# A relative-bias table in the first stage of a decoder layer: 128 computed rows per head, or one row copied in DRAM

**Profiler page.** One profiled execution on the slowest core, in us unless ns is written; L12 is line 12 of the kernel. 1 busy time (PEld: TensorE's weight loads), 2 busy tenths in 40 slices (PEclk: granted clock), 3 DMA queues, 4 the chain that ended last, 5 costly groups with the idle time before them and its releaser, 6 DMA issues.

```text
span 3972.2 us, 42993 instructions
## 1 busy us (share of the span) xinstructions
PE 3251.7 (82%) x12854; PEld 1540.7 (39%) x12854; DVE 2497.7 (63%) x6184; ACT 1195.4 (30%) x3455; POOL 1510.3 (38%) x1330
## 2 busy tenths in 40 slices
PE   7799988888694887788878888778887888788876
PEld 6444656665341333333333333333333333333332
DVE  2111246665375877767777777677777777778975
ACT  2110025555101333323333332333233323333332
POOL 0000004555101454445445444444444444444343
PEclk9899989999796999999999999999999999999999
DMA  9502138898427999999999999999999999999997
GB/s 380 192 33 47 48 131 263 290 318 297 172 91 291 421 422 420 421 421 421 415 414 419 410 415 419 416 418 418 414 412 421 416 414 410 421 414 418 413 409 310
DMA packets 282444, 1359.63 MB, mean 342 GB/s; under 512 B 38177, under 2 KB 59506, under 8 KB 147056
## 3 DMA queue, kind: packets, MB, share of 16 engines
q0 software_dynamic: 171648, 1170.53, 72.4%
q1 hardware_dynamic: 76420, 138.36, 10.0%
q10 hardware_dynamic: 34156, 48.13, 3.5%
HBM read 1327.55 MB, written 29.35 MB: 342 GB/s over the span
## 4 chain that ended last, share of the span: by engine, by line
DMA 42%; PE 12%; DVE 8%; issue 3%; POOL 2%; ACT 2%; ACTq 0%; POOLq 0%; DVEq 0%
DMA sb_ring<-in_uv,sb_experts 42%; PE psum L1673 11%; DVE sb_ring L1859 5%; POOL sb_ring L1636 2%; ACT sb_diag L1733 1%; PE psum L1660 1%; ACT sb_expert_w L1727 1%; ACT sb_gelu L1724 1%; DVE sb_si L1767 0%; DMA sb_iota<-in_const_iota 0%; DVE sb_eab L1782 0%; DVE sb_sv L1762 0%; DVE sb_ci L1767 0%; DVE sb_hot L1780 0%; DVE sb_bn L1876 0%
## 5 line engine op out<-in xcount | busy, mean ns | idle before, releaser
L1673 PE MATMUL psum<-sb_ring,sb_diag 128*128 128x512 f32 x4224 | 1976.6, 612 | 513.5 <-ACT sb_diag L1733 513.0
L1636 POOL DMA_INDIRECT sb_ring<-in_uv,sb_experts x1056 | 1264.3, 1197 | 1506.1 <-PE psum L1673 1247.4
L1859 DVE CUSTOM_DVE_ANT_0 sb_ring<-sb_ring,sb_h 128x1024 f32<-128x1024 f32 x1056 | 1288.9, 1226 | 675.1 <-DMA sb_ring<-in_uv,sb_experts 638.1
L1673 PEld LDWEIGHTS psum<-sb_ring,sb_diag 128*128 128x128 f32 x4224 | 784.8, 193 | 1681.1 <-ACT sb_diag L1733 849.6
L1724 ACT ACTIVATE sb_gelu<-sb_dots 128x2 f32<-128x2 f32 x528 | 107.3, 203 | 1792.9 <-DVE sb_dots L1859 1792.9
L923 POOL DMA_INDIRECT sb_v_pages<-in_cache_v,sb_v_row_of x240 | 229.7, 957 | 439.0 <-PE psum L950 217.3
L1733 ACT ACTIVATE sb_diag<-sb_ident,sb_expert_w 128x128 f32<-128x128 f32 x1024 | 355.2, 394 | 16.8
L1660 PE MATMUL psum<-sb_merged_pq,sb_h2T 128*128 128x512 f32 x576 | 272.2, 597 | 11.1 <-ACTq L91 11.1
L1727 ACT ACTIVATE sb_expert_w<-sb_gelu,sb_gates 128x1 f32<-128x1 f32 x1056 | 253.3, 286 | 17.4
L648 PE MATMUL psum<-sb_hT,sb_w_bcu 128*128 128x352 f32 x576 | 173.3, 464 | 8.2 <-PEq L65 8.2
L1660 PEld LDWEIGHTS psum<-sb_merged_pq,sb_h2T 128*128 128x128 f32 x576 | 110.3, 192 | 150.5 <-issue 138.9
(11 more groups left out here) (226 smaller groups left out, 2577.3 us busy)
## 6 DMA issues: line engine op xcount, KB each, us to landing
sb_low<-in_cache_k SPq DMA_DIRECT2D x256, 256.0 KB, 3.0
sb_w_ada<-in_w_ada SPq DMA_DIRECT2D x12, 2048.0 KB
sb_ring<-in_uv,sb_experts POOLq DMA_INDIRECT x1056, 16.9
sb_w_pq<-in_w_pq ACTq DMA_DIRECT2D x4, 2048.0 KB, 27.1
merged_scratch<-sb_merged ACTq DMA_DIRECT2D x8, 1024.0 KB
sb_merged_pq<-merged_scratch SPq DMA_DIRECT2D x4, 2048.0 KB
sb_w_bcu<-in_w_in SPq DMA_DIRECT2D x12, 512.0 KB, 7.0
sb_h<-h_scratch SPq DMA_DIRECT2D x9, 512.0 KB, 7.8
```

The costliest lines, as they stand in the source:

```text
L1636: pool.indirect_dma_start(ring[:, slot, :], None, uv, bass.IndirectOffsetOnAxis(ap=e_all[:, t, k + s:k + s + 1], axis=0))\
L1673: ins = nc.tensor.matmul(psum[:, 2 * (t % 2) + n, :], diag[:, q % CHAINS, s, :], ring[:, slot, D + n * BANK:D + (n + 1) * BANK], start=(k ...
L1859: nc.vector.tensor_tensor_reduce(ring[:, slot, 0:D], ring[:, slot, 0:D], h[:, t % 2, :], 1.0, 0.0, ALU.mult, ALU.add, dots[:, q % CHAINS, ...
```

**Old kernel.**

| what | value |
|---|---|
| median of 3 runs | 3972.68 us (3972.47 to 3973.9) |
| the profiled execution: its own time | 3974.03 us |
| its span in the trace | 3972.2 us |
| TensorE (PE) busy | 3251.7 us, 82% |
| VectorE (DVE) busy | 2497.7 us, 63% |
| ScalarE (ACT) busy | 1195.4 us, 30% |
| GpSimd (POOL) busy | 1510.3 us, 38% |
| memory traffic, mean over the span | 342 GB/s |
| share of DMA engines busy, 0 to 20, 20 to 40, 40 to 60 us | 0.93, 1.05, 1.04 |
| the same, 60 to 80, 80 to 100, 100 to 120, 120 to 140 us | 1.06, 1.06, 0.94, 0.68 |
| table matmuls (line 284), 24 | 5.17 us, 17.42 us long |
| table evictions (line 366), 4 | 1491 ns each |

**Computes.**

```python
shift1, scale1, gate1, shift2, scale2, gate2 = split(silu(c) @ w_ada + b_ada, 6)
...
s = einsum('bqhmd,bkhmd->bmhqk', q, k) * (ATT_HEAD_DIM ** -0.5)
dist = q_pos[:, None] - k_pos[None, :]
bias = rel_bias[_t5_bucket(dist)]              # 32 buckets, 4 heads
s = where(dist >= 0, s + bias, -inf)
...
q = (hb @ w_pq).reshape(PEER_BLOCK, PEER_HEADS, 2, PEER_HALF)
s = einsum('thpd,hpnd->thpn', q, sub_keys)
```

**Patch.** TensorE multiplies once, with the bias of all four heads as four columns, so that the result has four rows, one for each head. VectorE copies them from PSUM to SBUF once. ScalarE stores these four rows to a new scratch tensor in DRAM, waits until they have landed, and then issues four copies from DRAM to DRAM, each of which writes one row 128 times into the table of its head. The operand of 128 repeated columns and its copy are gone.

```diff
+        row_dram = nc.dram_tensor("bias_row_scratch", (H, TOEP), F32, kind="Internal").ap()
...
-        relw = sbuf(st, "rel_wide", [BUCKETS + 1, H, P])
         hot = sbuf(st, "onehot", [BUCKETS + 1, TOEP])
-        bias_rows = sbuf(st, "bias_rows", [P, H, TOEP])
+        bias_row = sbuf(st, "bias_row", [H, TOEP])
...
 # ScalarE
+                act.wait_ge(T["bias_copied"], 1)
+                act.dma_start(row_dram, bias_row[:]).then_inc(T["bias_row_stored"], 16)
+                act.wait_ge(T["bias_row_stored"], 16)
                 for h in range(H):
-                    act.wait_ge(T["bias_copied"], h + 1)
-                    act.dma_start(toep_dram[h], bias_rows[:, h, :]).then_inc(T["bias_stored"], 16)
+                    act.dma_start(toep_dram[h], row_dram[h:h + 1, :].to_broadcast([P, TOEP])).then_inc(T["bias_stored"], 16)
...
 # TensorE
-                pe.wait_ge(T["rel_wide"], 1)
-                for h in range(H):
-                    if h >= 2:
-                        pe.wait_ge(T["bias_copied"], h - 1)
-                    for n, (a, width) in enumerate(cuts):
-                        ins = nc.tensor.matmul(psum[:, BIAS[h % 2] + n, 0:width], relw[:, h, :], hot[:, a:a + width],
-                                               start=True, stop=True)
-                    ins.then_inc(T["bias_psum"], 1)
+                pe.wait_ge(T["rel_ready"], 1)
+                for n, (a, width) in enumerate(cuts):
+                    ins = nc.tensor.matmul(psum[0:H, 3 + n, 0:width], rel[:], hot[:, a:a + width], start=True, stop=True)
+                ins.then_inc(T["bias_psum"], 1)
...
-                pe.wait_ge(T["bias_copied"], H)
+                pe.wait_ge(T["bias_copied"], 1)
...
 # VectorE
-                step(nc.vector.tensor_copy(relw[:], over(rel[:], P)))
-                step.tell(T["rel_wide"])
-                for h in range(H):
-                    dve.wait_ge(T["bias_psum"], h + 1)
-                    f = psum[:, BIAS[h % 2]:BIAS[h % 2] + 3, :].rearrange("p b n -> p (b n)")[:, 0:TOEP]
-                    step(nc.vector.tensor_copy(bias_rows[:, h, :], f))
-                    step.tell(T["bias_copied"])
+                step.tell(T["rel_ready"])
+                dve.wait_ge(T["bias_psum"], 1)
+                step(nc.vector.tensor_copy(bias_row[:], psum[0:H, 3:6, :].rearrange("p b n -> p (b n)")[:, 0:TOEP]))
+                step.tell(T["bias_copied"])
```

More of the change, by code:

```diff
@@ L130, in build @@
         eps = sbuf(top, "eps", [P, 1])
-        tensors = dict(nc=nc, A=A, sem=sem, sbuf=sbuf, psum=psum, toep_dram=toep_dram, x1_dram=x1_dram,
+        tensors = dict(nc=nc, A=A, sem=sem, sbuf=sbuf, psum=psum, toep_dram=toep_dram, row_dram=row_dram, x1_dram=x1_dram,
                        h2_dram=h2_dram, m_dram=m_dram, mod_dram=mod_dram, ident=ident, ones=ones, lam=lam, eps=eps)
@@ L167, in build, with condition @@
         peer(**tensors)
-def condition(nc, A, sem, sbuf, psum, mod_dram, toep_dram, m_dram, ident, ones, modT, lam, eps, **_):
+def condition(nc, A, sem, sbuf, psum, mod_dram, toep_dram, row_dram, m_dram, ident, ones, modT, lam, eps, **_):
     NBLK, SL = 2 * 6, 3
@@ L192, in condition @@
         T = {n: sem("cd_" + n) for n in
-             ("rel_land rel_wide bias_psum bias_copied bias_stored consts silu cT_psum cT_sbuf sub_land sub_psum sub_copied "
+             ("rel_land rel_ready bias_row_stored bias_psum bias_copied bias_stored consts silu cT_psum cT_sbuf sub_land sub_psum sub_copied "
               "wqT_psum wqT_ready m_psum m_copied mod_copied mod_stored modT_psum lam_arg lam_exp lam_row lam_bc "
@@ L200, in condition @@
         cuts = [(a, min(BANK, TOEP - a)) for a in range(0, TOEP, BANK)]
-        BIAS = (0, 3)
         TURNED = (7, 0, 1, 2)
```

**Forecast.** The DMA engines set the pace in the first 120 us, with the critical path starting at ScalarE. A wait of +9.5 us less 1 us won back gave +8.5 us, so 3981 us, range 3975 to 3986.

**After the run.** Run time stayed within half a per cent, up by 0.23%.

The changed kernel takes 3978.64 us (median of 20 runs, 3970.7 to 3987.16), the kernel before, run beside it, 3969.39 us (20 runs, 3964.27 to 3973.9): 9.25 us more. The ratio is 1.0023, with a 95% interval of 1.0016 to 1.0029. The profiled execution after took 3980.67 us, its span is 3978.9 us.

A forecast was written before the change was run, and what follows sets the result against it.

The forecast's parts named there:

- Nothing is gained by fewer matmuls and evictions: Condition stage: smaller matmuls and single eviction bring nothing; ScalarE, held by w_pq loads until 24.6, reaches stores at 28.1 us.
- The row lands at 45 to 46 us: ScalarE's queue: the small row store waits behind 8 MB of w_pq, which ends near 44 us.
- Four issues and the copy: ScalarE after the row lands: four issues and the sub-key copy start TensorE at 48 to 49 us, not 38.8.
- The table copies take 6.5 us: DMA engines after the wait: four table transfers of 0.65 MB each at 400 GB/s take 6.5 us.
- the stage: The condition stage, the kernel's first 120 us, where the change was said to act; forecast 8.5 us longer in sum.
- The stage wins back 1 us: Rest of the condition stage: little slack, so only 1 us of the 9.5 us loss is recovered.
- The next w_ada request at about 57 us: Condition stage: the fourth w_ada block is asked for at about 57 us, against 47.20; DMA engines idle until then.
- The way to the other side: ScalarE's queue: row store overtakes w_pq, lands near 31 us, sub-key copy 4 us earlier, 3970 us; no separate chance given.
- one term: TensorE's later start in the condition stage, put into the sum as +9.5 us.
- another: The slack won back later in the condition stage, put into the sum as -1 us.

The follow-up runs named there:

- GpSimd's queue: The changed kernel with row store, wait and four copies moved from ScalarE to GpSimd; 3972.29 us, ratio 1.0013 (1.0004 to 1.0022) to the kernel before.

**Why the prediction was right.**

The forecast was 3981 us, slower by 8.5 us; measured were 3978.64 us, and 9.25 us more than the kernel before beside it (3969.39 us, where the forecast started from 3972.68). The main cause of the slowdown is the wait that the change puts into ScalarE's order: a small store is queued behind 8 MB of weight loads, of which 4.0 MB were still to move, ScalarE stands until it has landed, 16.8 us after the issue, and the copy of the sub-keys that TensorE needs comes behind, 9.99 us later than before. With this wait alone added to the kernel before, and nothing else of the change, the kernel took 3979.91 us against 3968.58 (ratio 1.0027, 1.0018 to 1.0037). With the row stored between the second and third weight load, so that it had landed when ScalarE came to the wait, and all else as in the change, it took 3970.39 us (1.0004, 0.9995 to 1.0013).

Point by point:

- Nothing is gained by fewer matmuls and evictions: right. ScalarE came to its first store at 28.15 us, against 28.11.
- The row lands at 45 to 46 us, because w_pq ends near 44: right to within 0.1 us, with luck in the working. It went back from the last table store of the kernel before, put as landed at 50.7 us if it was the one with the shortest time, by 6.5 us for four stores. That store landed 15.9 us after its issue, at 53.1, and the stores moved from 43.3 to 52.2 us, about 9; the two errors cancel. In the changed kernel the DMA engines fall from 354 GB/s at 42 to 44 us to 18 at 44 to 46, and ScalarE went on at 44.93. The Trainium skill, "DMA: Bandwidth & Descriptors", section "Two DMAs through the same engine are not ordered", says that descriptors in one queue of a DMA engine start in order; the 16.8 us that the 20 KB needed in ScalarE's queue agree, as do 5.2 us in GpSimd's queue, where nothing was ahead of them, with loads of w_pq and w_ada under way in the other two.
- Four issues and the copy put TensorE at 48 to 49 us, 9 to 10 us later: right, 48.80, 9.99 us later. The issues took 0.62 us each, where 0.45 or a little more was put.
- The table copies take 6.5 us: wrong. From DRAM to DRAM they took about 10 us. It hardly counted, because they ran in time in which nothing else was queued: in the kernel before with the wait alone, the stores from SBUF took about 6.5 us and were through 4 us earlier, the DMA engines then stood idle the longer, and the fourth w_ada block was asked for only 0.49 us sooner. When the copies ran without the wait, in the changed kernel with the row stored earlier, the stage ended 0.74 us late, which bounds what they cost there.
- The stage wins back 1 us: 1.45. TensorE's restart is 9.99 us late, the end of the stage 8.54. The 1 us had no working behind it, and it is not fixed: in the kernel before with the wait alone, where the restart was 10.56 us late, the stage won back 3.66.
- The next w_ada request at about 57 us: right, 57.44. In 40 to 60 us 3.03 MB less were moved, 7.6 us at 400 GB/s.
- The way to the other side, the small store overtaking the loads and landing near 31 us: it did not; the row landed just before 44.93.

The sum at the end of the stage, 8.54 us, is the forecast of 8.5; the path is right, but the match to 0.04 us is luck, with one term half a microsecond too small and another as much the other way. That the medians differ by 9.25 us and the two profiled spans by 6.7 lies within the spread of single runs (10 us before, 16 after), which is not explained here.

**What to carry to other kernels.**

Before an engine is made to wait for a small transfer, look at what is queued ahead of it on the same queue: here 20 KB landed only when the loads ahead were through, 16.8 us after the issue. Issue the store ahead of as many of the large loads as its data allow: moved ahead of two of the four, it still moved over 16 us after its issue, but it landed by the time ScalarE came to the wait. Work saved on engines that are not on the path, here eighteen matmuls and three evictions, does not pay for one wait on the engine that is.

**What the runs showed of the hardware that was not expected.**

The four copies from DRAM to DRAM, each of which read one row of 5116 bytes 128 times, moved 2.62 MB in about 10 us: 159 to 381 GB/s in windows of 2 us, with the DMA engines 0.85 to 0.93 busy. Stores of the same rows from SBUF ran at 404 to 409 GB/s, 1.01 busy, behind the same wait. So the same bytes took about half as long again (about 10 us against 6.4).

These copies differ from the stores in two things, the source in DRAM and the one row read 128 times; which of them costs the time is not told apart.

The profile's granted clock has to be held against the durations. Where TensorE goes on after 17.4 us of idle time in the changed kernel, the view shows 0.50, the lower of the two levels (1.2 GHz); where it goes on after 18.1 us in the kernel before with the wait alone added, the view shows 1.00. Yet the first eight matmuls after the restart took 1.97 us in both, about 0.25 us each, and the same matmuls 0.15 each later on (0.61 us for four at 53.19 us, with the wait alone). The trace with the wait alone has its first record of the clock at 53.2 us; the view prints 1.00 ahead of it because there is none.
